# Conditioning sums spread inside the next group's tile, and four pieces of VectorE and ScalarE work moved, in a hybrid decoder layer

## What was changed

Conditioning sums: the "mod" tiles go, all but the last. An "ada" tile now ends with the spread of the previous one's sums, in columns 256 to 512 of its own bank; VectorE reads that part out, and then copies the row sums to SBUF itself, where ScalarE did. The strips of the second gate, which nothing reads, are neither loaded nor computed; those of the first are added on VectorE from the spread half. The number of filling steps at each point follows the shorter list. Key norm: of the ten steps of head tile 0 behind the tile x == 2, five stay and five move behind x == 3, 8 and 9. Lower bounds: ScalarE's exponential moves to just ahead of the first decays, and VectorE's four operations behind the first hats. Read-outs: the two products that need neither the last state nor QT come ahead of the wait for them. HGRN: in the last head tile VectorE's copies and fills for the HGRN levels come behind one point instead of ahead of it.

```diff
@@ -150,31 +150,23 @@
         tiles.append(("ada", g, g, (0, 256)))
         pending.append(g)
 
-    def one_mod():
-        if pending:
-            g = pending.pop()
-            tiles.append(("mod", g, g, (0, 256)))
-
     hg = lambda part, h: win[:, :, HG_COL + P * (HG * part + h):HG_COL + P * (HG * part + h + 1)]
     for h in range(HG):
         g = group("in", [(hg(1, h), 0, P), (hg(2, h), P, P)], KD, 256)
         tiles.append(("f", h, g, (0, P)))
-        one_mod()
         one_ada()
         tiles.append(("i", h, g, (P, 2 * P)))
-        one_mod()
         one_ada()
         g = group("in", [(hg(0, h), 0, P), (hg(3, h), P, P)], KD, 256)
         tiles.append(("q", h, g, (0, P)))
         tiles.append(("o", h, g, (P, 2 * P)))
-        one_mod()
         one_ada()
         gate((5, 4, 2, 3)[h])
-        one_mod()
         one_ada()
     g = group("in", [(win[:, :, ML_COL:ML_COL + 256], 0, 256)], KD, 256)
     tiles.append(("cq", 0, g, (0, P)))
-    one_mod()
+    g_last = pending.pop()
+    tiles.append(("mod", g_last, g_last, (0, 256)))
     tiles.append(("cq", 1, g, (P, 2 * P)))
     c0 = ML_COL + 256
     g = group("in", [(win[:, :, c0:c0 + 160], 0, 160), (win[:, :, c0 + 144:c0 + 160], 160, 16),
@@ -239,7 +231,7 @@
         outs = sb("outs", [P, 12, W])
         GATES = sb("gates", [P, 6, T])
         G1 = sb("gate1", [P, 2, COLS])
-        G2 = sb("gate2", [P, 2, COLS])
+        G2 = sb("gate2", [P, 2, OWN_COLS])
         PAD = sb("padded", [P, 4, T])
         arena = sb("arena", [P, 47, T])
         banks = ctx.enter_context(nc.psum_tensor("bank", [P, 8, T], F32))
@@ -437,6 +429,8 @@
 
             return sem(f"bank_free{i % 2}"), i // 2 + 1
 
+        summed_before = {t[1]: u[1] for t, u in zip([t for t in tiles if t[0] == "ada"][1:], [t for t in tiles if t[0] == "ada"])}
+
         tile_at = {(t[0], t[1]): i for i, t in enumerate(tiles)}
 
 
@@ -448,9 +442,8 @@
 
 
 
-        POINTS = ([3, 2] + [2, 2] * 2 + [2, 1] * 3 + [2, 1, 2] + [1] * 5) * RW_TILES
-        POINTS[-5:] = [2] * 5
-        POINTS += [9, 2, 4, 2, 2, 1, 1, 1, 1] + [0, 0, 3, 1] + [1, 0, 1, 0, 1, 1] + [4]
+        POINTS = ([3, 2] + [2, 1] * 5 + [2, 1, 2] + [1] * 5) * RW_TILES
+        POINTS += [7, 2, 4, 2, 2, 1, 1, 1, 1] + [0, 0, 3, 1] + [1, 0, 1, 0, 1, 1] + [4]
         done_steps = np.cumsum(POINTS).tolist()
         assert sum(POINTS) >= len(FILL), (sum(POINTS), len(FILL))
 
@@ -512,13 +505,13 @@
                     b = a["ada_b"].rearrange("(j d) -> j d", d=D)
                     for gate, v in ((G1, b[2]), (G2, b[5])):
                         by_half = v.rearrange("(p h c) -> h p c", p=2, h=2)
-                        by_strip = v.rearrange("(p s c) -> s p c", p=2, s=4)
                         for h in range(2):
                             sp.dma_start(gate[OWN * h:OWN * (h + 1), :, 0:OWN_COLS], by_half[h].partition_broadcast(OWN)
                                          ).then_inc(sem("ld_gate_bias"), 16)
-                        for x in range(4):
-                            sp.dma_start(gate[STRIP * x:STRIP * (x + 1), :, OWN_COLS:COLS], by_strip[x].partition_broadcast(STRIP)
-                                         ).then_inc(sem("ld_gate_bias"), 16)
+                    by_strip = b[2].rearrange("(p s c) -> s p c", p=2, s=4)
+                    for x in range(4):
+                        sp.dma_start(G1[STRIP * x:STRIP * (x + 1), :, OWN_COLS:COLS], by_strip[x].partition_broadcast(STRIP)
+                                     ).then_inc(sem("ld_gate_bias"), 16)
                 if g == g_of("cq", 0):
 
                     sp.wait_ge(sem("rw_hats"), RW_TILES)
@@ -588,6 +581,17 @@
                 if i >= 2:
                     pe.wait_ge(*freed(i - 2))
                 return ps[i % 2]
+
+            def spread(g, o):
+
+                row = sums[:, ada_no[g] % 2, :]
+                if 12 <= ada_no[g] < 20:
+                    for m in range(2):
+                        q = pe.matmul(o[:, m:m + 1], row[:, P * m:P * (m + 1)], ones[:, 0:1], start=True, stop=True)
+                else:
+                    half = ada_no[g] % 2
+                    q = pe.matmul(o[OWN * half:OWN * (half + 1), :], ones[:, 0:OWN], row, start=True, stop=True)
+                return q
 
             def own_rows(o, lhs, w, first, last):
 
@@ -628,19 +632,12 @@
                         q = pe.matmul(o[:, 0:HALO + W - t0], by_k(g)[:, k, m0:m1], hwin[:, k, t0:], start=k == 0, stop=k == depth - 1)
                 elif kind == "ada":
                     q = row_sums(g, o)
+                    if g in summed_before:
+                        pe.wait_ge(*freed(tile_at["ada", summed_before[g]]))
+                        q = spread(summed_before[g], o[:, 256:512])
                 elif kind == "mod":
                     pe.wait_ge(*freed(tile_at["ada", g]))
-                    row = sums[:, ada_no[g] % 2, :]
-                    if 12 <= ada_no[g] < 20:
-                        for m in range(2):
-                            q = pe.matmul(o[:, m:m + 1], row[:, P * m:P * (m + 1)], ones[:, 0:1], start=True, stop=True)
-                    else:
-                        half = ada_no[g] % 2
-                        pe.matmul(o[OWN * half:OWN * (half + 1), 0:OWN_COLS], ones[:, 0:OWN], row, start=True, stop=True)
-                        for m in range(2):
-                            x = 2 * half + m
-                            q = pe.matmul(o[STRIP * x:STRIP * (x + 1), OWN_COLS:COLS], ones[:, 0:STRIP],
-                                          row[:, P * m:P * (m + 1)], start=True, stop=True)
+                    q = spread(g, o[:, 256:512])
                 else:
                     kn = groups[g][2]
                     paired = kind == "up" and kn == 2
@@ -932,12 +929,14 @@
                     if c < CHUNKS - 2:
                         point()
 
+                for h in range(2):
+                    hs, b = slice(64 * h, 64 * h + 64), ps[4 + h]
+                    pe.matmul(b[hs, 0:W], WY[:, 1, h, 1, 64:128], RBK[:, h, 0, :], start=True, stop=False)
+                    pe.matmul(b[hs, 0:W], VTK[:, PAIRS - 1, hs], RBK[:, h, 1, :], start=False, stop=True)
                 pe.wait_ge(sem("state_ready"), 8 * j + 8)
                 pe.wait_ge(sem("q_ready"), j + 1)
                 for h in range(2):
                     hs, b = slice(64 * h, 64 * h + 64), ps[4 + h]
-                    pe.matmul(b[hs, 0:W], WY[:, 1, h, 1, 64:128], RBK[:, h, 0, :], start=True, stop=False)
-                    pe.matmul(b[hs, 0:W], VTK[:, PAIRS - 1, hs], RBK[:, h, 1, :], start=False, stop=True)
                     for c in range(2):
                         ch = CHUNKS - 2 + c
                         q = pe.matmul(b[hs, 64 * c:64 * c + 64], YH[hs, 64 * ch:64 * ch + 64], QT[hs, 64 * c:64 * c + 64],
@@ -1204,13 +1203,10 @@
             def read_out(i):
 
                 kind, arg = tiles[i][0], tiles[i][1]
-                if kind in ("mod", "proj"):
+                if kind in ("mod", "proj", "ada"):
                     return
                 b = ps[i % 2]
                 act.wait_ge(sem("tile_ready"), i + 1)
-                if kind == "ada":
-                    act.activation(sums[:, ada_no[arg] % 2, :], b[:, 0:256], ACT.Copy).then_inc(sem(f"bank_free{i % 2}"), 1)
-                    return
                 if kind == "f" or kind == "i":
 
                     act.wait_ge(sem("rw_hats"), arg + 1)
@@ -1291,9 +1287,6 @@
             stage(0)
             shift_or_high(len(OPEN_BLOCKS) - 1)
             stage(1)
-            act.wait_ge(sem("small_set"), 3)
-            act.activation(small[:, 44:48], small[:, 40:44], ACT.Exp).then_inc(sem("small_read"), 1)
-
 
             act.wait_ge(sem("rw_mixed"), 1)
             act.activation(LORA[0:64, :], LORA[0:64, :], ACT.Tanh).then_inc(sem("lora_in"), 1)
@@ -1323,6 +1316,8 @@
             for i in range(8, N_RW):
                 stage_after(i)
                 if i == N_RW - 4:
+                    act.wait_ge(sem("small_set"), 3)
+                    act.activation(small[:, 44:48], small[:, 40:44], ACT.Exp).then_inc(sem("small_read"), 1)
                     decays(0)
             for j in range(RW_TILES):
                 def token_major(n, bank):
@@ -1533,17 +1528,26 @@
 
                 kind, arg, g, _ = tiles[i]
                 b = ps[i % 2]
-                if kind == "mod":
-                    n = ada_no[g]
+                if kind == "mod" or (kind == "ada" and g in summed_before):
+                    n = ada_no[g if kind == "mod" else summed_before[g]]
                     dve.wait_ge(sem("tile_ready"), i + 1)
+                    b = b[:, 256:512]
                     if 12 <= n < 20:
                         q = dve.tensor_tensor(mod[:, 2 * n:2 * n + 2], b[:, 0:2], vec[:, 2 * n:2 * n + 2], add)
                     else:
-                        dve.wait_ge(sem("ld_gate_bias"), 192)
-                        part = slice(OWN * (n % 2), OWN * (n % 2) + OWN)
```

(40 more changed lines are left out.)

## The computation

```python
mod = (silu(c) @ ada_w + ada_b).reshape(B, 6, D_MODEL)      # 6144 conditioning values
sh1, sc1, g1, sh2, sc2, g2 = [mod[:, j] for j in range(6)]
h = rmsnorm(x) * (1 + sc1) + sh1
u = h @ w_in                                                # rwkv, hgrn, attention and gate columns
# RWKV-7 branch, per head of 64
kk = k * k_k;  kk = kk / max(sqrt(sum(kk * kk)), 1e-12)     # the key norm
k = k * (1 + (a - 1) * k_a)
S = S * w + (S @ a_t) b_t^T + v k^T;  y = S @ r             # scan over tokens, here in chunks of 64
# HGRN2 branch
p = softmax(hgrn_lb, axis=0);  lb = cumsum(p, axis=0) - p[0:1]   # the lower bounds
f = lb + (1 - lb) * sigmoid(fz);  key = (1 - lb) * sigmoid(-fz)
# attention branch, then
y = sum_i sigmoid(G_i) * (o_i @ P_i)
x = x + g1 * (y @ w_out)
h = rmsnorm(x) * (1 + sc2) + sh2
x = x + g2 * (W_down( silu(conv_g) * conv_v )),  conv = causal width-3 conv of h @ W_up
out = rmsnorm(x) * final_norm_w
```

## Baseline

| | before |
| --- | --- |
| time, median of 3 runs | 564.34 us (561.31 to 568.17) |
| span of the profiled execution, slowest core (core 7) | 556.4 us |
| spans of the 8 cores | 545.9 to 556.4 us |
| TensorE matmul busy | 498.6 us (90%) |
| VectorE busy | 278.2 us (50%) |
| ScalarE busy | 172.2 us (31%) |
| GpSimd busy | 46.2 us (8%) |
| chain that ended last | TensorE 63%, DMA 12%, VectorE 10%, ScalarE 6% |
| HBM read | 107.48 MB, 194 GB/s over the span |

### Its profile

The page is one execution under the profiler, slowest core; times in us unless marked ns, Lnnn a source line. Parts: engine busy times, 40 slices in busy tenths (PEclk is TensorE's granted clock), DMA queues, the critical chain, the costliest instruction groups (busy, mean ns, idle before and its releaser), DMA issues.

```text
span 556.4 us, 15026 instructions; the slowest of 8 cores (545.9 to 556.4 us)
## 1 busy us (share of the span) xinstructions
PE 498.6 (90%) x6712; PEld 350.2 (63%) x6712; DVE 278.2 (50%) x610; ACT 172.2 (31%) x309; POOL 46.2 (8%) x30
## 2 busy tenths in 40 slices
PE   0798999899998999899889989999899899999993
PEld 0446767677756776577657756667455566777662
DVE  0648575884643354234544572496855221544521
ACT  4264343322331233124222512244654112111110
POOL 0002440330011000200030002000100000000000
PEclk9999999999997999699999989999999999999998
DMA  7999933433287227821693257406669999999992
GB/s 221 332 293 279 224 97 87 140 106 125 78 230 226 78 78 215 242 79 39 191 273 108 74 176 211 149 1 134 204 221 277 323 295 334 298 322 309 340 320 84
DMA packets 87478, 108.70 MB, mean 195 GB/s; under 512 B 11100, under 2 KB 57718, under 8 KB 87415
## 3 DMA queue, kind: packets, MB, share of 16 engines
q1 hardware_dynamic: 86695, 105.52, 62.4%
q10 hardware_dynamic: 720, 2.23, 1.4%
HBM read 107.48 MB, written 0.26 MB: 194 GB/s over the span
## 4 chain that ended last, share of the span: by engine, by line
PE 63%; DMA 12%; DVE 10%; ACT 6%; SPq 5%; issue 3%; DVEq 0%; ACTq 0%
PE bank L672 13%; DMA wring<-in_w_in 8%; PE bank L677 6%; PE bank L619 6%; PE bank L621 5%; PE bank L620 5%; PE bank L628 4%; DMA arena<-in_ffn_w_down 4%; SPq L485 3%; PE bank L603 3%; PE bank L840 2%; PE bank L877 2%; PE bank L856 2%; PE bank L977 1%; SPq L488 1%
## 5 line engine op out<-in xcount | busy, mean ns | idle before, releaser
L619 PE MATMUL bank<-hhi,whi 128*128 128x512 f32 (+1 forms) x152 | 64.3, 423 | 5.0 <-DVEq L1695 4.0
L569 POOL TENSOR_TENSOR wlo<-wring,whi 128x1024 fp32r<-128x1024 f32 (+1 forms) x18 | 42.3, 2356 | 302.2 <-ACT whi L1192 302.2
L621 PE MATMUL bank<-hhi,wlo 128*128 128x512 f32 (+1 forms) x152 | 60.0, 395 | 0.0
L620 PE MATMUL bank<-hlo,whi 128*128 128x512 f32 (+1 forms) x152 | 59.9, 394 | 0.0
L672 PE MATMUL bank<-arena,late 128*64 128x256 f32 x352 | 41.4, 383 | 0.5 <-issue 0.5
L1192 ACT ACTIVATE whi<-wring 128x1024 fp32r<-128x1024 f32 (+1 forms) x19 | 19.2, 1032 | 64.1 <-PE bank L621 30.4
L619 PEld LDWEIGHTS bank<-hhi,whi 128*128 128x128 f32 (+1 forms) x152 | 28.2, 185 | 12.4 <-DVEq L1695 4.6
L672 PEld LDWEIGHTS bank<-arena,late 128*64 128x64 f32 x352 | 24.2, 137 | 13.8 <-issue 3.3
L621 PEld LDWEIGHTS bank<-hhi,wlo 128*128 128x128 f32 (+1 forms) x152 | 28.4, 187 | 6.9
L1783 DVE TENSOR_TENSOR arena<-bank,const 128x256 f32<-128x256 f32 x20 | 8.5, 425 | 47.6 <-PE bank L856 47.6
L620 PEld LDWEIGHTS bank<-hlo,whi 128*128 128x128 f32 (+1 forms) x152 | 28.3, 186 | 4.7
(11 more groups left out here) (359 smaller groups left out, 893.9 us busy)
## 6 DMA issues: line engine op xcount, KB each, us to landing
wring<-in_w_in SPq DMA_DIRECT2D x20, 1024.0 KB, 7.3
wring<-in_ada_w SPq DMA_DIRECT2D x19, 1024.0 KB, 6.9
arena<-in_ffn_w_up SPq DMA_DIRECT2D x36, 512.0 KB, 13.9
wring<-in_w_in SPq DMA_DIRECT2D x16, 512.0 KB, 6.5
arena<-in_ffn_w_down SPq DMA_DIRECT2D x7, 1024.0 KB, 22.9
arena<-in_ada_w SPq DMA_DIRECT2D x5, 1024.0 KB, 13.6
arena<-in_w_out SPq DMA_DIRECT2D x4, 1024.0 KB, 14.5
wring<-in_ffn_w_up SPq DMA_DIRECT2D x8, 512.0 KB, 12.9
```

The lines of the kernel that those rows point to most:

```text
L569: pool.tensor_tensor(split_part(wlo, u, i), by_k(g)[:, :, m0:m1], split_part(whi, u, i).bitcast(F32), ALU.subtract).then_inc(sem("w_lo"), 1)
L619: pe.matmul(o, hi[:, k, :], hhi[:, k, :], start=k == 0, stop=False)
L620: pe.matmul(o, hi[:, k, :], hlo[:, k, :], start=False, stop=False)
L621: q = pe.matmul(o, lo[:, k, :], hhi[:, k, :], start=False, stop=k == depth - 1)
```

## Timing with the edit

New time over old: 0.9956, so close to no change.

| | before | after |
| --- | --- | --- |
| time, median of 20 runs each | 563.65 us (561.03 to 586.41) | 561.04 us (557.37 to 566.77) |
| ratio, 95% interval | 1 | 0.9956 (0.9935 to 0.9976) |
| span of the profiled execution, slowest core | 556.4 us (core 7) | 559.0 us (core 4) |
| TensorE matmul busy | 498.6 us | 499.6 us |
| VectorE busy | 278.2 us | 282.8 us |

The kernel became 0.4% faster, about 2.5 us, where 11 to 12 us were forecast. In some executions the cores of one die show a lower clock and take some per cent longer; the ranges hold these too, the ratios leave them out.

A forecast was written before the change was run, and what follows sets the result against it. TensorE was taken to bound the first 350 us, full transfers the part after about 415 us. Terms 3.2 + 5 + 1.8 + 2.2 = 12 us, plus about 2, less 2, gave 12 us off: 552.5 us, range 546 to 560.

The forecast's parts named there:

- the sum: First 350 us: removed waits of about 12 us, about 2 more from strip products and fewer switches, 2 given back: 12 off.
- The danger that was named, VectorE's 16 copies: Conditioning tiles: VectorE about 1 us later each, TensorE waits at masked steps, transfers swallow the rest; about 568 us; slower 0.04.
- 2 us were charged: Given back for VectorE taking 16 copies of about 0.4 us from ScalarE and splitting gate additions in its mask-and-add chain.
- The waits named: TensorE's waits: conditioning tiles 3.6 and 2.4 us, gate tile 1.8, read-outs 2.2, opening tiles 4.0; about 12 us to gain.
- 3.2 forecast: Opening tiles: moved key-norm steps remove a 2.2 us wait, the lower-bound chain gives about 1 us of another 1.7.
- the forecast's terms for them: Opening 3.2 us from key norm and lower bounds, gate tile 1.8 from later HGRN copies, read-outs 2.2 from early products.
- what is gained ahead moves the end: After about 415 us transfers are full but start when attention frees the arena, so earlier gains should move them too; unsized.

## Afterwards

### Why the prediction was wrong

The forecast was 552.5 us, 546 to 560, faster; the kernel took 561.04 us against 563.65, a ratio of 0.9956 (0.9935 to 0.9976).

**The main cause.** Shortening the list of filling tiles moved ScalarE's wait for weights ahead of copies that TensorE needs. The list holds the projection tiles whose steps TensorE takes at fixed points between the small products of a head tile. ScalarE splits the next input weights into a high and a low part as soon as the filling is five steps from their tile, and stands until they have landed. Before, each head tile took 32 steps and a group of the list had 32 (31 in the first), so this stood behind the two copies of the WY products, which come near the end of the chain of products, in all four head tiles. After, a head tile takes 30 steps and a group has 28: the list runs two steps further ahead in each head tile. The split lands ahead of the WY copies in head tile 1, ahead of the copy of the turned triangle in head tile 2 and ahead of the WY copies again in head tile 3. On core 4 ScalarE stood 10.04, 13.08 and 4.06 us for the transfers there, and TensorE idled 8.0, 8.4 and 3.6 us for the copies behind, 20.0 us in all. With nothing changed but the number of filling steps at the points (28 in each of the first three head tiles, 36 in the last) the kernel took 541.56 us, 0.9589 of before; with the split copies alone held behind the WY copies the three waits went and it took 0.968 of before. So the change as written leaves about 20 us lying there, some 15 of them by the place of the split alone.

The Trainium skill says in "PSUM — Partial Sum Buffer", section "Engine vs sequencer instructions", that ScalarE's queue is strict first in, first out. By that rule one transfer that isn't there holds up every copy behind it; the trace agrees, with 10.04 us of standing on core 4 and the WY copies at 212.57 us, when their products had ended at about 204.

**The step that failed** was the sum, which counted the waits that the change removes and none that it could make outside VectorE. The list was read for which tile waits for which bank, and not for when ScalarE stages weights, which the same list decides. The danger that was named, VectorE's 16 copies, did not decide the result: they take 0.42 us each, and the waits of TensorE on VectorE that are new are two of 0.5 us, where 2 us were charged. But the waits for ScalarE hid it. With the number of filling steps repaired as above TensorE waits 4.7 us for VectorE's copies and additions of the states (core 3), and with the split copies held back 4.9 us (core 5), against 1.4 us with the other four moves of the change alone (core 0), where ScalarE still makes the 16 copies. That the copies cause the difference was not tested.

**What held, and what was sized too small.** The waits named did go: 6.0 us ahead of the conditioning tiles, 2.2 ahead of the read-outs and 1.8 at the gate tile to nothing, the opening's from 4.0 to 0.6; the first head tile began 3.7 us earlier, against 3.2 forecast. Without the conditioning part the four moves (key norm, lower bounds, early products of the read-outs, HGRN copies behind a point) brought the kernel to 551.52 us, 0.9746 of before. That is some 14 us, where the forecast's terms for them give 3.2 + 1.8 + 2.2 = 7.2 us: these terms were half of what they are worth. In the profiles 2.4 us of it are clock in the head tiles (7.8 us before, 5.4 with the four moves), and the rest is not attributed.

**Another size that was missed** is what a wait costs. In the forecast a wait of 1.7 us was worth 1.7 us. The rows show TensorE at half clock, 1.2 GHz instead of 2.4, for some 10 us from such a wait: on core 7 before, a wait of 1.70 us ended at 224.3 us, and the granted clock was 0.57 on average from 222 to 234. From the first head tile to the first branch projection the changed kernel took 288.0 us and the one with 28 filling steps in each of the first three head tiles (the paced one) 269.0, mean of the cores. The waits of TensorE from 110 to 350 us are 21.6 and 10.3 us, 11.3 apart, and the lowered clock took 10.9 and 0.8 from 160 to 350 us, 10.1 apart; the two overlap, since the clock is already low in the longer waits. Not every wait was followed by a slow stretch: on core 2 before, the clock took 1.7 us in the same stage.

**Transfers at the end.** That what is gained ahead moves the end with it held in part. With the filling paced the up tiles began 20.7 us earlier than before (436.3 against 457.0, mean of the cores), and the last product came 17.6 us earlier (526.1 against 543.7): 3.1 us were given back, most of it in the down products, where the waits for weights went from 1.1 to 3.6 us, mean of the cores. In the changed kernel 3.1 us were lost between the start of the up tiles and the last product in another way: none of its cores waits for the down weights, but from 456 to 556 us a lowered clock took 7.6 us, against 2.9 before and 3.6 with the filling paced, mean of the cores. The windows of TensorE on core 4, with the same clock in them on core 5 of that die:

```profile
460.00:468.00 8.00, 8.00 (x140) 1.00 0.99 322
470.00:484.00 14.00, 14.00 (x198) 0.81 0.98 302
484.00:494.00 10.00, 10.00 (x146) 0.99 1.01 328
496.00:510.00 14.00, 14.00 (x198) 0.81 1.00 309
```

TensorE is busy throughout, and the granted clock falls to 0.81 and returns, without a wait. The Trainium skill tells in "TensorE: Matmul & The Clock Gate", Part 1, of a peak-current limiter that takes a whole die to 13/16 of the clock (81.2%) under dense matmuls on several of its cores and holds it there while the load lasts. The trace agrees with the level: 0.81 on all four cores of the die from 470 to 484 us. It differs in the rest: from 484 to 494 us the clock is back at 0.98 to 0.99 with TensorE busy throughout, and from 496 to 510 us cores 4 and 5 are at 0.81 while cores 6 and 7 of the same die are at 1.00. Why the changed kernel met the lower level more than the kernel before was not tested and stays open.

### What to carry to other kernels

When a list drives several engines, a shorter list moves everything that is placed by counting its steps: look at each engine's order again, and at prefetches first, since an engine that works in order and stands for a transfer holds up every copy behind it. Keep the steps taken in one round equal to the steps that a round of the list holds, so that the lead does not drift from round to round. Price a wait of TensorE at more than its length: here the half clock took about half as much again (10.9 us beside 21.6 us of waits after, 7.8 beside 16.2 before), and next to nothing where no wait was over 2 us (0.8 beside 10.3).

### What the hardware showed that I had not expected

A slow stretch of TensorE can last far longer than the idle time that it follows: 1.70 us idle on core 7 before, then a granted clock of 0.5 from 224 to 232 us, and full clock only at 234, although the engine was busy 9.72 of the 12 us from 222. And there is a second lowered level, 0.81, that comes without any idle time, here in stretches of 14 us with 10 us at nearly full clock between them, on two cores of a die at the same times, while the other two share the first of these stretches and not the second.
